# A tuned one-layer inference step: plain products in the first feed-forward pair, and five smaller reorderings of loads and casts

**Profile.** One profiled execution on the slowest core, in us unless ns is written; L12 is line 12 of the kernel. 1 busy time (PEld: TensorE's weight loads), 2 busy tenths in 40 slices (PEclk: granted clock), 3 DMA queues, 4 the chain that ended last, 5 costly groups with the idle time before them and its releaser, 6 DMA issues.

```text
span 1936.7 us, 29828 instructions
## 1 busy us (share of the span) xinstructions
PE 1845.1 (95%) x11901; PEld 1736.8 (90%) x11901; DVE 940.2 (49%) x1347; ACT 701.5 (36%) x1154; POOL 850.4 (44%) x545
## 2 busy tenths in 40 slices
PE   5999999999899999979999899999999989999999
PEld 3687899898788889859999789999999989999998
DVE  3350026445365655026742864444444455764864
ACT  4521134332544543226322533333333324542542
POOL 2221112212322231123365687676676638881840
PEclk8999999999999999989999899999999989999999
DMA  6122525443534345655342233232232266662522
GB/s 183 38 73 80 162 67 168 137 128 90 160 100 110 100 143 179 235 216 190 120 145 78 101 87 91 67 90 76 67 100 67 67 241 215 200 210 94 202 72 90
DMA packets 215221, 243.95 MB, mean 126 GB/s; under 512 B 25434, under 2 KB 178846, under 8 KB 215090
## 3 DMA queue, kind: packets, MB, share of 16 engines
q1 hardware_dynamic: 200748, 224.43, 37.3%
q10 hardware_dynamic: 13318, 17.57, 2.5%
q0 software_dynamic: 1024, 0.13, 0.1%
HBM read 186.68 MB, written 55.42 MB: 125 GB/s over the span
## 4 chain that ended last, share of the span: by engine, by line
PE 79%; DVE 8%; issue 4%; ACT 3%; DMA 3%; POOL 2%; SPq 1%; ACTq 1%; DVEq 0%; POOLq 0%
PE pair L2614 17%; PE bank L2276 14%; PE pair L2636 8%; PE bank L2512 7%; PE bank L2614 6%; PE bank L2227 5%; PE pair L2512 5%; PE pair L2401 3%; PE bank L2636 3%; PE pair L2227 2%; PE pair L2386 2%; PE pair L2206 1%; DVE xfl L2071 1%; DMA wdr<-in_w_down 1%; PE pair L2374 1%
## 5 line engine op out<-in xcount | busy, mean ns | idle before, releaser
L2614 PE MATMUL pair<-xfh,wfh 128*128 128x264 f32 x920 | 264.9, 288 | 8.1 <-DVE xfl L2071 8.1
L2614 PE MATMUL pair<-xfh,wfl 128*128 128x264 f32 x920 | 263.6, 287 | 0.0
L2614 PE MATMUL pair<-xfl,wfh 128*128 128x264 f32 x920 | 262.8, 286 | 0.0
L2276 PE MATMUL bank<-acth,fwh 128*128 128x352 f32 x768 | 259.3, 338 | 2.9 <-DVE nrow L1880 1.9
L1075 POOL TENSOR_TENSOR fwl<-fraw,fwh 128x1024 fp32r<-128x1024 f32 x32 | 78.9, 2468 | 402.7 <-ACT fwh L1341 402.7
L2276 PE MATMUL bank<-acth,fwl 128*128 128x352 f32 x768 | 247.8, 323 | 0.0
L2276 PE MATMUL bank<-actl,fwh 128*128 128x352 f32 x768 | 247.4, 322 | 0.0
L1281 POOL TENSOR_TENSOR wdl<-wdr,wdh 128x1024 fp32r<-128x1024 f32 x66 | 164.7, 2499 | 114.6 <-ACT wdh L1708 114.0
L1263 POOL TENSOR_TENSOR wfl<-rawA,wfh 128x512 fp32r<-128x512 f32 x105 | 141.1, 1345 | 112.9 <-ACT wfh L1606 112.9
L2181 DVE TENSOR_TENSOR hbl<-hbr,hbh 128x352 fp32r<-128x352 f32 x66 | 147.4, 2237 | 83.9 <-ACT hbh L1710 83.9
L2614 PEld LDWEIGHTS pair<-xfh,wfh 128*128 128x128 f32 x920 | 175.3, 191 | 9.9 <-DVE xfl L2071 7.3
(11 more groups left out here) (421 smaller groups left out, 4668.0 us busy)
## 6 DMA issues: line engine op xcount, KB each, us to landing
wdr<-in_w_down SPq DMA_DIRECT2D x66, 512.0 KB, 3.8
rawA<-in_w_gu SPq DMA_DIRECT2D x43, 512.0 KB, 5.6
fraw<-in_w_in SPq DMA_DIRECT2D x32, 512.0 KB, 5.1
kvg<-in_cache_kv SPq DMA_DIRECT2D x32, 512.0 KB, 8.7
scratch_zT<-fout ACTq DMA_DIRECT2D x24, 528.0 KB, 4.0
scratch_hf<-hst SPq DMA_DIRECT2D x44, 264.0 KB, 3.1
hbr<-scratch_hf SPq DMA_DIRECT2D x66, 176.0 KB, 3.9
gs<-scratch_zT SPq DMA_DIRECT2D x16, 528.0 KB, 3.6
```

Of the source, the lines that this page charges most:

```text
L2276: ins = nc.tensor.matmul(BANK[u % 2][:, 0:TW], w[j][:, k, :], x[:, k, cut(t)], start=m == 0, stop=m == 3 * KC - 1)
L2614: ins = nc.tensor.matmul(out, w[i][:, f, k * P:(k + 1) * P], x[j][f][:, k, sub(s)], start=k == 0 and (i, j) == (0, 0), stop=k == 3 and (i, ...
```

**Starting point.**

| | us |
|---|---|
| median of 3 runs | 1936.11 |
| lowest, highest | 1936.02, 1936.76 |
| profiled execution, its own time | 1938.37 |
| span of the profile | 1936.7 |
| TensorE matmuls busy | 1845.1 (95%) |
| VectorE, ScalarE, GpSimd busy | 940.2, 701.5, 850.4 |
| mean granted TensorE clock | 0.983 |

**Reference program.**

```python
D_MODEL = 1024; SEQ = 1024; DEC_BATCH, DEC_SEQ = 8, 4; PAST_LEN, PAGE_SIZE = 512, 128
H_M, DK_M, DV_M = 4, 128, 128; H_F, DH_F = 8, 64; D_FF = 2816; PLE_DIM = 256

def fox_sample(q, k, v, lf, cache_k, cache_v, cache_lf, page_table):
    db, t = q.shape[:2]
    kp = cache_k[page_table].reshape(db, -1, H_F, DH_F)
    vp = cache_v[page_table].reshape(db, -1, H_F, DH_F)
    lfp = cache_lf[page_table].reshape(db, -1, H_F).astype(jnp.float32)
    n_past = kp.shape[1]
    past_cum = jnp.cumsum(lfp, axis=1)
    f_past = (past_cum - past_cum[:, -1:]).transpose(0, 2, 1)
    f_new = jnp.cumsum(lf, axis=1).transpose(0, 2, 1)
    lp = jnp.einsum('bthd,bshd->bhts', q, kp).astype(jnp.float32) * F_SCALE
    lp = lp + f_new[..., None] - f_past[:, :, None, :]
    ln = jnp.einsum('bthd,bshd->bhts', q, k).astype(jnp.float32) * F_SCALE
    ln = ln + f_new[..., None] - f_new[:, :, None, :]
    ln = jnp.where(jnp.tril(jnp.ones((t, t), dtype=bool)), ln, -jnp.inf)
    p = jax.nn.softmax(jnp.concatenate([lp, ln], axis=-1), axis=-1).astype(v.dtype)
    return (jnp.einsum('bhts,bshd->bthd', p[..., :n_past], vp)
            + jnp.einsum('bhts,bshd->bthd', p[..., n_past:], v))

def merge_out(x, y_m, m_o, g_mh, y_f, gates, w_pa, w_pb, w_out):
    bn, t = x.shape[:2]
    hm = rmsnorm(y_m.astype(x.dtype), g_mh) * jax.nn.sigmoid(m_o).reshape(bn, t, H_M, DV_M)
    a = hm.reshape(bn, t, W_M) @ w_pa
    b = y_f.reshape(bn, t, W_F) @ w_pb
    ga, gb = gates
    return x + (jax.nn.sigmoid(ga) * a + jax.nn.sigmoid(gb) * b) @ w_out

def ffn_and_ple(x, p, g_ffn, w_gu, w_down, g_ple, w_ple_gate, w_ple_proj):
    gu = rmsnorm(x, g_ffn) @ w_gu
    x = x + (jax.nn.silu(gu[..., :D_FF]) * gu[..., D_FF:]) @ w_down
    gate = jax.nn.sigmoid(rmsnorm(x, g_ple) @ w_ple_gate)
    return x + gate * (p.astype(x.dtype) @ w_ple_proj)
```

**Patch.** The first pair is computed as a plain 2x2 block product: eight products of 24 matmuls instead of fourteen of 12, each over both halves of the contraction, straight from the normalised blocks b11, b21, b12, b22. The sums t1 to t4 are made while it runs, on VectorE alone, and the casts move to two tiles at once. ScalarE takes 19 of the 24 projection copies instead of 16. The second pair is the first with seven products. Besides: in the linear-attention heads the row broadcasts and the last rows of keys and values are loaded in another order and behind other waits; the second group of cache pages is loaded in halves, the keys as soon as the first group's logits are done, the values later; two thirds of the attention output are split into buffers of their own (yh5, yl5) before the sampled tokens' part is there, and the load of the output gate (mo5) and the squares of the heads wait for the two products that read those buffers; the casts of the first two down steps stand ahead of the last pair's last activations on ScalarE and VectorE; the residual is reloaded in eight pieces, one at each of the down steps 6 to 13, instead of at once at step 3.

```diff
+        yh5 = [at(f"yh5_{t}", t_base + 2 * t * HM * TW * 4, [P, HM, TW], F32R) for t in range(2)]
+        yl5 = [at(f"yl5_{t}", t_base + (2 * t + 1) * HM * TW * 4, [P, HM, TW], F32R) for t in range(2)]
...
+        hst0 = at("hst_first", t_base - 2 * KC * P * 4, [P, 2, 2 * HT])
...
-        HIGHS = [(f, i) for i in range(4) for f in (0, 2, 3)] + [(f, i) for f in (1, 4, 6, 5) for i in range(4)]
...
+        HIGHS = [(x, m) for x in ("b11", "b21", "b12", "b22", "t3", "t2", "t4", "t1") for m in range(2)]
+        FORM = {"b11": 0, "t2": 1, "b21": 2, "t3": 3, "b12": 4, "t1": 4, "t4": 5, "b22": 6}
+        PJ_DVE = 5
...
@@ -654,8 +660,13 @@
 
         def weight_form(n, f):
             a11, a12, a21, a22 = blocks_of(n)
+            if n == 0:
+                return (a11, a12, a21, a22)[f]
             s2, s3 = (sx[:, j].rearrange("p (k n) -> p k n", k=4) for j in range(2))
             return (a11, s2, a12, s3, a21, a22, a12)[f]
+
+        def weight_slot(n, f):
+            return f if n else 3 + f
...
@@ -679,18 +690,21 @@
         def bank_p(n, f, s):
             return BANK[(14 * n + 2 * f + s) % 8][:, 0:HT]
 
+        def bank_first(h, up, s):
+            return BANK[(6 + 4 * h + 2 * up + s) % 8][:, 0:HT]
+
...
         def projected(eng, u):
 
-            if u < 8:
+            if u < PJ_DVE:
                 eng.wait_ge(pj_outd, u + 1)
             else:
-                eng.wait_ge(pj_outa, u - 7)
+                eng.wait_ge(pj_outa, u - PJ_DVE + 1)
...
-                if g:
-                    sp.wait_ge(us_mm, g)
+
+            def load_kv_tails(g):
+                c = slice(g * DM, (g + 1) * DM)
                 for q, buf in enumerate((k_in, v_in)):
                     sp.dma_start(buf[0:NS, NCH, :], plane(q)[SEQ:T, c]).then_inc(kv_in, 16)
...
             def load_rows(g):
                 if g:
-                    sp.wait_ge(head_done, g)
-                for r, buf in enumerate((rB, aB, nmB)):
+                    sp.wait_ge(h_done, g)
+                for r, buf in ((1, aB), (2, nmB), (0, rB)):
+                    if g and r == 0:
+                        sp.wait_ge(us_mm, g)
                     sp.dma_start(buf[:], o["rows"][g + r * HM:g + r * HM + 1, :].partition_broadcast(P).rearrange("p a t -> p (a t)")).then_inc(rows_in, 16)
                 sp.dma_start(cst[:], a["state_C"][0][:, g:g + 1].rearrange("b a d e -> d (b a) e")).then_inc(cs_in, 16)
...
+            def load_half_pages(half, done):
+
+                for n in range(GB * PAGES):
+                    at_p = GB * PAGES + n
+                    page = sp.value_load(ptb[0:1, at_p:at_p + 1], min_val=0, max_val=NPOOL - 1)
+                    sp.dma_start(kvg[:, n // PAGES, n % PAGES, half * W:(half + 1) * W],
+                                 a["cache_kv"][bass.ds(page, 1), :, half * W:(half + 1) * W].rearrange("a p n -> p (a n)")).then_inc(done, 16)
...
             for n in range(FILL_END[1] + 3, FIRST + CHUNKS):
+                if n == FIRST + CHUNKS - 1:
+                    sp.wait_ge(l4_mm, 1)
+                    load_half_pages(0, kvg_in[1])
                 load_chunk3(n)
...
             sp.wait_ge(o4_mm, 1)
-            load_pages(1, 0, GB * PAGES)
+            load_half_pages(1, kvv_in)
...
             sp.wait_ge(o4_mm, 2)
             sp.dma_start(hst5[:], o["hT"].rearrange("(c p) t -> p c t", p=P)).then_inc(h5_in, 16)
+            sp.wait_ge(b_mm, 2)
             sp.dma_start(mo5[:], o["zT"][0:W, :].rearrange("(c p) t -> p c t", p=P)).then_inc(mo5_in, 16)
...
-            sp.wait_ge(t2_done, 4)
-            sp.wait_ge(xf_lo[3], 4)
+            sp.wait_ge(t2_done, 2)
+            sp.wait_ge(xf_lo[3], 2)
             load_hidden(1)
-            for n in range(2, PAIRS):
-                sp.wait_ge(wf_lo, 7 * (n - 1))
+            store_hidden(0)
+            sp.wait_ge(hf_st[0], 32)
+            load_hidden(2)
+            for n in range(3, PAIRS):
+                sp.wait_ge(wf_lo, weights_before(n - 1))
                 load_hidden(n)
...
             for n in range(3, STEPS):
                 load_down(n)
-                if n == 3:
+                if n == 6:
                     for j in range(2):
                         sp.wait_ge(hf_st[j], 16 * PAIRS)
                     sp.wait_ge(xs_st, 16 * KC)
-                    sp.dma_start(XR[:], o["xS"].rearrange("(k p) t -> p k t", p=P)).then_inc(xr2_in, 16)
+                if 6 <= n < 6 + KC:
+                    sp.dma_start(XR[:, n - 6, :], o["xS"][(n - 6) * P:(n - 5) * P, :]).then_inc(xr2_in, 16)
                 if n >= 5 and (n - 5) % 4 == 0 and n < 37:
...
@@ -1209,6 +1244,8 @@
                 split_piece(n, n // 2 + 1, n % 2, wha[n % 2][:], wla[n % 2][:])
                 if n == 1:
                     pool.wait_ge(h5_in, 16)
+                    pool.wait_ge(b_mm, 2)
+                    pool.sem_inc(spare, 1)
                     for h in range(HM):
                         nc.gpsimd.tensor_tensor(rvm[:, h, :], hst5[:, h, :], hst5[:, h, :], ALU.mult).then_inc(hsq, 1)
...
+            def low_weight(n, f):
+                pool.wait_ge(wf_hi, weights_before(n) + f + 1)
+                nc.gpsimd.tensor_tensor(wfl[:, f].rearrange("p (k n) -> p k n", k=4), weight_form(n, f),
+                                        wfh[:, f].rearrange("p (k n) -> p k n", k=4).bitcast(F32), ALU.subtract).then_inc(wf_lo, 1)
 
             for n in range(1, PAIRS):
                 a11, a12, a21, a22 = blocks_of(n)
+                sums = 4 * (n - 1)
                 pool.wait_ge(ra_ld[n % 2], 32 * (n // 2 + 1))
-                pool.wait_ge(wf_lo, 7 * n)
+                pool.wait_ge(wf_lo, weights_before(n))
                 if n == 1:
                     for j in range(3):
                         pool.wait_ge(pj_st[j], 16 * KC)
+                    low_weight(1, 0)
                 nc.gpsimd.tensor_tensor(weight_form(n, 3), a11, a21, ALU.subtract).then_inc(ws_done, 1)
-                pool.wait_ge(ws_done, 4 * n + 1)
+                pool.wait_ge(ws_done, sums + 1)
...
-            act.wait_ge(y5_in, 16)
+                if f == 15:
+                    act.wait_ge(cleared, 1)
+                    act.sem_inc(started, 1)
+                    act.wait_ge(y5_in, 16)
+                    act.wait_ge(o4_mm, 2)
+                    for t in range(2):
+                        nc.scalar.copy(yh5[t][:], yst5[:, :, cut(t)]).then_inc(y5_hi, 1)
+
             act.wait_ge(y4_done, 2)
-            for t in range(NT):
+            for t in (2, 0, 1):
                 nc.scalar.copy(acth[:, 4:8, cut(t)], yst5[:, :, cut(t)]).then_inc(y5_hi, 1)
...
             def sigmoid5(c):
@@ -1597,13 +1628,15 @@
 
             def high_weight(n, f):
                 act.wait_ge(ra_ld[n % 2], 32 * (n // 2 + 1))
-                if f in (1, 3, 4):
-                    act.wait_ge(ws_done, 4 * n + 3)
-                if f == 6:
-                    act.wait_ge(ws_done, 4 * n + 4)
-                if n:
-                    act.wait_ge(p_mm, 14 * (n - 1) + 2 * f + 2)
-                nc.scalar.copy(wfh[:, f].rearrange("p (k n) -> p k n", k=4), weight_form(n, f)).then_inc(wf_hi, 1)
+                if n and f in (1, 3, 4):
+                    act.wait_ge(ws_done, 4 * n - 1)
+                if n and f == 6:
+                    act.wait_ge(ws_done, 4 * n)
+                if n == 1 and f >= 3:
+                    act.wait_ge(p_mm, 6 if f < 5 else 8)
+                if n > 1:
+                    act.wait_ge(p_mm, products_before(n - 1) + 2 * f + 2)
+                nc.scalar.copy(wfh[:, weight_slot(n, f)].rearrange("p (k n) -> p k n", k=4), weight_form(n, f)).then_inc(wf_hi, 1)
...
+            def high_form(x, m):
+                if x in ("b11", "b12"):
+                    act.wait_ge(xnorm, 2 * m + 2)
+                elif x in ("b21", "b22"):
+                    act.wait_ge(xnorm, 2 * m + 6)
+                elif x == "t3":
+                    act.wait_ge(t3_done, m + 1)
+                elif x == "t2":
+                    act.wait_ge(t2_done, m + 1)
+                elif x == "t4":
+                    act.wait_ge(t4_done, m + 1)
+                else:
+                    act.wait_ge(t1_done, m + 1)
+                    act.wait_ge(p_mm, 8)
+                nc.scalar.copy(split_form(xfh, x, m), x_form(x, m)).then_inc(xf_hi, 1)
+
+            def silu_first(h, out, done):
+                for s in range(2):
+                    act.wait_ge(p_mm, 4 * h + s + 1)
+                    nc.scalar.activation(out[:, s], bank_first(h, 0, s), ACT.Silu).then_inc(done, 1)
+
+            out = PJ_DVE
+            for count, (x, m) in zip((3, 3, 3, 3, 3, 4), HIGHS):
+                for u in range(out, out + count):
                     proj_out(u)
-                act.wait_ge(xnorm, 2 * i + 2)
-                high_form(0, i, b11)
-                high_form(2, i, b21)
-                act.wait_ge(t3_done, i + 1)
-                nc.scalar.copy(xfh[3][:, i], t3x[:, i]).then_inc(xf_hi, 1)
```

(199 more changed lines are left out.)

105 lines of the change are left out of this document (25 added, 80 removed).

**Estimate beforehand.** TensorE was taken to set the time almost everywhere. Entry 15.5 us and single waits 13.5 sum to 29, less 3 for new waits, giving 1910 us, between 1899 and 1921; faster by over 0.2% was given 0.93.

**Outcome.** The edit saved 1.7% of the run time.

The kernel takes 1902.72 us (median of 4 runs, 1900.78 to 1907.24) against 1936.16: the ratio is 0.9829, with a 95% interval from 0.9815 to 0.9844, a gain of 33.4 us. The profiled execution took 1907.24 us, the longest of the four; its span is 1905.2 us, 31.5 less than before.

What follows compares the result with a forecast made beforehand.

Steps and rivals of the forecast that it cites:

- The entry: Feed-forward entry: the first pair's 44 us become a plain pair's 23.3 plus 5 of waits, about 15.5 us saved.
- 5 us of waits left: Feed-forward entry: allowance for the second pair's weights, loadable only after the third sum, and late GpSimd sums and low parts.
- the forecast's start at 1090: Feed-forward entry: projections of the layer's embedding run out near 1090; the pair before ends near 1134, 44 us later.
- the strongest way to the other side: Late second-pair weights and a clock fall restore the entry's 44 us; other gains are eaten: 1941 us; slower given 0.04.
- GpSimd's absence: Feed-forward entry: VectorE makes the normalised blocks while projections run, and GpSimd leaves it alone there; no separate size.
- The pages: Paged attention: the 4.7 us wait for cache pages goes nearly entirely, 4.5 us saved.
- The down steps: Down steps: about 3.5 us from the activations' low part and 1.5 from the down weights' low part.
- the wait of 3.9 (activations' low part): Placed at the first down step: 3.9 us waiting for the activations' low part, about 3.5 saved.
- that of 4.8 (weights' low part): Down weights' low part: 4.8 us at the longest, read as residual reload crowding weight loads; pieces save 1.5.
- The attention output: Attention output's low part: its 5.3 us wait mostly goes; gate tile and head squares wait for two products, so 4.
- 3 us for new waits: Whole kernel: deduction of 3 us from the summed gain of 29 for waits the change might add.

**Why the prediction was right, and which terms were off.**

**The main cause.** The change gains 33.4 us (1936.16 to 1902.72) because it takes waits of TensorE away in five places, and behind the long ones (3.4 to 5.3 us) stretches at half clock. The largest is the first feed-forward pair: in the traces, cut into stages at matmuls that all kernels have, the feed-forward pairs' stage took 480.8 us instead of 494.6, and with the plain pair alone the kernel took 1923.99 us, 12.9 less. Second are the down steps, 364.8 us instead of 373.3, nearly all of it by the residual's reload in pieces: with the reload at once again and all else changed, that stage took 373.8 us (and the kernel 1915.96, 13.2 more). The split pages shorten the paged attention from 95.3 to 87.9 us; without them (with the plain pair alone) it is 95.1.

**The entry, forecast at 15.5 us, gave 13 to 14.** The forecast was a pair of 192 matmuls at full pace in 23.3 us, with 5 us of waits left. The plain pair took 23.3 us with no gap. These waits of TensorE in the kernel before (line, whom for, us in total, times, longest), all in the first pair, have no counterpart in the plain pair:

```profile
PE pair L2614 <- DVE xfl L2071: 8.1, 8, 1.6
PE bank L2614 <- POOL xfl L1236: 5.4, 2, 3.4
```

What remained was larger than 5: 4.7 us for the second pair's weights, 0.4 at another wait for them, and the 24 matmuls behind took 4.50 us instead of 2.91, together 6.7; and the plain pair began 21.9 us behind the norm's sums, where the forecast's start at 1090 is 21.2. The place of the remaining wait was forecast rightly: load, then sums on GpSimd. So was the clock's fall behind it, as the strongest way to the other side; it cost 1.6 us and not the gain.

**GpSimd's absence was named as a help, and the entry's gain hangs on it.** VectorE in the kernel before (start, us, line, operation, count), while GpSimd worked on the same blocks:

```profile
1084.45 3.62 DVE L2066 SCALAR_TENSOR_TENSOR XR<-XR,gv,rvB 128x1056 f32<-128x1056 f32 x2
...
1100.78 7.03 DVE L2071 TENSOR_TENSOR xfl<-XR,xfh 128x528 fp32r<-128x528 f32 x4
```

A normalisation took 1.81 us, and a low part of 528 elements 1.76; after the change 1.25 for the one and 1.25 for 1,056 elements of the other. With 22 subtractions that nothing uses on GpSimd over the same stretch the kernel after took 1909.63 us, 6.9 more, and its entry stage 9.5 more, of the 13.8 that this stage had gained. The Trainium skill, page "SBUF — State Buffer", section "Who interferes with whom", states that a VectorE instruction with two SBUF inputs contends with a GpSimd instruction that reads SBUF. The low parts here are of that kind, and 1.25 against 1.77 us agrees. The added subtractions take no work off VectorE, as GpSimd's share of the sums did before, so they show that the gain needs a quiet GpSimd and not how it divides between that and the plain order. The plain order with GpSimd still helping was not run, and that division stays open.

**The pages, forecast at 4.5, gave 7.4, because a wait was priced at its idle time.** The kernel before around that wait (us; busy time of TensorE's matmuls and weight loads, of VectorE, ScalarE, GpSimd; granted clock, DMA share, GB/s):

```profile
825.00:830.00 5.00, 1.38 (x5) 0.51 (x4) 0.00 (x0) 0.00 (x0) 0.00 (x0) 0.95 1.03 401
830.00:835.00 5.00, 3.94 (x20) 0.98 (x24) 0.00 (x0) 0.00 (x0) 0.00 (x0) 0.50 0.38 126
835.00:840.00 5.00, 5.00 (x33) 3.17 (x26) 1.04 (x3) 0.81 (x2) 0.00 (x0) 0.87 0.00 0
```

After 4.7 us of idleness the granted clock is 0.50 for five us and 0.87 in the next five: of its two levels, 2.4 and 1.2 GHz, TensorE works at the lower for some 6 us. The kernel after has 1.00 in the same work. So 4.7 of idle time cost 7.4.

**The down steps, forecast at 5.0, gave 8.5, and the two waits were assigned the wrong way round.** The prediction gave the wait of 3.9 (activations' low part) to the first down step, and that of 4.8 (weights' low part) to the residual reload. TensorE in the kernel before:

```profile
1568.13 0.63 PE L2636 MATMUL pair<-hbh,wdh 128*128 128x352 f32 x1 [4.77 <-POOL wdl L1281]
...
1590.25 0.40 PE L2636 MATMUL pair<-hbh,wdh 128*128 128x352 f32 x1 [3.85 <-DVE hbl L2181]
```

The brackets hold the idle time before the matmul and what ended it. The first, at 1568.13, is the first down step, waiting for its weights to be split; the second stands at the fifth step, behind a weight load that took 15.5 us to land after the reload. The timeline shows this where the list of waits, summed by line, does not. In the kernel after the first is gone, and another stands at the fourth step:

```profile
1555.31 0.40 PE L2740 MATMUL pair<-hbh,wdh 128*128 128x352 f32 x1 [3.27 <-DVE hbl L2177]
```

There VectorE finishes the last pair's activations behind the second early cast, their store leaves later, and the load of activations queued behind that store lands at 1553. The order costs VectorE 1.3 us; more comes from GpSimd, which by the early casts splits the second step's weights (2.41 us from 1542.30) while VectorE makes those last activations. The two products in the kernel after, and below it in the kernel with the reload at once, where that split began only behind them and the wait at this step was 0.23 us:

```profile
1542.08 2.92 DVE hst L2173 x2
```

```profile
1539.58 0.70 DVE hst L2172 x2
```

With the casts of the first two down steps put back behind the last activations this wait was gone, the 4.8 was back, and the down stage took 365.7 us instead of 364.8. So the early casts gave almost nothing that can be told from the spread; the pieces gave the stage's gain. Both were forecast as gains, with 3.5 for the casts and 1.5 for the pieces. That their sum of 5.0 came near the 8.5 is luck. The four combinations, from the end of the last pair's products to the end:

| | reload at once | in pieces |
|---|---|---|
| casts behind | 375.3 | 365.7 |
| casts ahead | 373.8 | 364.8 |

The kernel before, with casts behind and the reload at once too, took 373.3 us there: differences of 2 us in this table show nothing.

**The attention output, forecast at 4, gave 2.3.** The merge, from the paged attention's last product to the norm's sums, took 216.8 us instead of 219.1. The wait of 5.3 went, but the two early products wait 1.44 and 1.11 us, others 1.75 and 0.98, as long together. What was gained is near the slow stretch that stood behind the long wait, where the granted clock was 0.51 and 24 matmuls took 6.89 us instead of 3.82:

```profile
867.68 6.89 PE bank L2512 x24
```

Around the four short waits the granted clock of the kernel after is 1.00.

**The heads were left out of the sum, and gave 4 in three of four traces.** The new order of loads took 4.8 us of waits out of the heads; three kernels with this part needed 479.4 us there, the kernel before and the one without it 483.6 and 483.4. The profiled run of the change took 484.0: it had lost the gain to the clock (below), which may be part of why its four runs spread over 6.5 us.

**The sum.** The terms less 3 us for new waits gave a gain of 26 us, and 31.5 lie between the two spans. The stages hold the new waits already, so the 3 come back; the pages gave 2.9 more and the down steps 3.5 more; the entry and the attention output gave 3.4 less, the heads 0.4 less. The medians differ by 33.4, 2 more than the spans; where these 2 lie no trace shows. That 1910 came within 7.3 us of the result is in part luck, since the misses run both ways and two waits had the wrong cause.

**What to carry to other kernels.**

Price a long wait of TensorE at its idle time and at the slow matmuls behind it: here 4.7 us of idleness cost 7.4, while four short waits of 0.98 to 1.75 us, 5.3 together, left the clock at 1.00. Before a wait is assigned to a cause, find its instant in the timeline; two waits of 4.8 and 3.9 us in the same loop had causes that the list of waits could not tell apart. Work on GpSimd beside VectorE has a price on VectorE: with GpSimd kept busy the entry took 9.5 us longer. A large transfer in the queue of the steady loads is best cut into pieces, and the more so the sooner the loop starts: here the same bytes at once cost 9 us in the down steps.

**What the runs showed of the hardware.**

TensorE's clock fell without idle time that the trace shows. The heads in the kernel after, and below them in the kernel before (us; busy time of TensorE's matmuls and weight loads, of VectorE, ScalarE, GpSimd; granted clock, DMA share, GB/s):

```profile
342.00:346.00 4.00, 4.00 (x28) 3.01 (x26) 0.00 (x0) 0.00 (x0) 0.00 (x0) 1.00 0.02 4
346.00:350.00 4.00, 4.00 (x26) 3.85 (x26) 0.00 (x0) 0.57 (x2) 0.00 (x0) 0.79 0.00 0
350.00:354.00 4.00, 4.00 (x15) 4.00 (x14) 3.39 (x2) 0.54 (x1) 0.00 (x0) 0.50 0.92 256
```

```profile
346.00:350.00 4.00, 4.00 (x28) 3.27 (x27) 0.00 (x0) 0.38 (x2) 0.00 (x0) 1.00 0.00 0
350.00:354.00 4.00, 4.00 (x25) 3.79 (x25) 3.20 (x2) 1.17 (x3) 0.00 (x0) 1.00 0.80 228
```

TensorE is busy throughout, but what it did before was a run of small products (32 rows by 32 columns, 128 by 4); then 24 matmuls that elsewhere take 3.87 us took 6.60, most of them at the lower level. The same products in the kernel before were followed by full clock. That happens in some heads and not in others: the stage that was freed of 4.8 us of waits took 479.4 us in three traces and 484.0 in the fourth. What decides it is not shown.

GpSimd's slowing of VectorE was not the same for all work: with subtractions of 352 elements on GpSimd a low part took 1.42 times as long (1.77 and 1.25 us for 1,056 elements); beside the strided sums and splits of the kernel before it took 2.8 times as long per element (1.76 us for 528). In that kernel one sum of 528 elements ran just before GpSimd's work began, the next one beside it:

```profile
1078.54 0.71 DVE t3x L2080
1082.81 1.71 DVE t3x L2080
```

At the down steps a low part of 352 elements took 0.52 us with GpSimd at rest (kernel after, 1537.82) and 2.43 beside a GpSimd subtraction of 2.38 (casts put back, 1547.26): about as long as the subtraction itself.
